# Layer 1's feed-forward: the tile that is multiplied in plain fp32 moves from the fourth up tile to the second down tile of each chunk

## The chip, the cores and the metric

The kernel runs on the 8 cores of one Trainium2 chip, the same program on each with its own data. The time is device microseconds of the slowest core; that of a kernel is the median of its runs.

## The reference, cut to what matters

A two-layer streaming encoder. Layer 1 ends with a convolutional feed-forward (fp32 throughout), which is where the change lies:

```python
def conv_ffn(h, buf, w_up, conv_w, conv_b, w_down):
    T = h.shape[1]
    u = h @ w_up                                        # 1024 -> 2 * 2816
    ue = jnp.concatenate([buf.astype(u.dtype), u], axis=1)
    c = ue[:, 0:T] * conv_w[0]
    for j in range(1, CONV_W):                          # CONV_W = 3
        c = c + ue[:, j:j + T] * conv_w[j]
    c = c + conv_b
    g, val = jnp.split(c, 2, axis=-1)
    y = (jax.nn.silu(g) * val) @ w_down                 # 2816 -> 1024
    return y, ue[:, -(CONV_W - 1):]
```

Then `x = x + y` and a final RMSNorm. Each core has 82 rows of x here (16 of its sample stream, 2 of halo, 64 of the prompt).

## The kernel before, in words

**Two ways to multiply.** Most products are made from parts: ScalarE (ACT) copies a weight tile into a rounded high part (`round_to`, L489, tile `w_hi`), VectorE (DVE) subtracts that from the raw tile for the low part (`rest_to`, L498, `w_lo`), the activations are split likewise, and TensorE (PE) adds three matmuls of type fp32r: high by high, high by low, low by high. A tile in the set `NATIVE` is not split; PE multiplies it as plain fp32, in one matmul instead of three. In the trace such a matmul leaves two records.

**Layer 1's feed-forward** (`ffn1_*`, L1901 to L2183) works in 11 chunks of 256 hidden columns. Chunk i has four up tiles (`UP1[i]`, each two of the eight 128-row blocks k of the input, by 512 columns) and two down tiles (`DN1[i]`, j = 0 and 1, each 128 hidden columns by 1024 outputs). All weights come as numbered tiles of 512 KB, in the order in which PE uses them: 118 to 121 are the up tiles of chunk 0, 122 to 125 of chunk 1, 126 to 129 of chunk 2, 130 and 131 the down tiles of chunk 0, 132 to 135 the up tiles of chunk 3, and so on: four up tiles, then two down tiles, to 183. In the kernel before, `NATIVE` holds the fourth up tile of each chunk: 121, 125, 129, 135, 141, ...

**Order on PE** (`ffn1_pe`): for each i up(i), then the first half of down(i-2), then the turn of chunk i (four transposes, L1943), then the second half of down(i-2). Turn 0 and turn 1 stand instead in the middle of up(1) and up(2), between k = 3 and k = 4 (L1925). A turn waits until ACT has copied the chunk's 82 rows out of PSUM (`up_rows`, L2011, semaphore `u_rows`); that copy waits for the whole of up(i).

**Order on ACT** (`ffn1_act`): the weight splits are placed by hand. `ahead(i, n)` is the tile n - 1 behind the first up tile of chunk i; `round_to(act, ahead(i, 12))` splits every tile up to it that is not split yet and not in `NATIVE`. In i = 0 this stands ahead of the copy of chunk 0:

```python
                round_to(act, ahead(i, (12, 10, 11)[min(i, 2)]))    # L1998
                ...
                    act.activation(US[i % 2][:, :], PS[0:N1, UB[i % 2], :], ACT.Copy, scale=RT[:, 2:3]).then_inc(u_rows, 1)
```

In each later round ACT also has `first_tap` (L2043: it copies the turned chunk out of PSUM as `up_cols`, L2051, then makes the first convolution tap, L2057), the SiLU, and the high part of the gated values (`gated_hi`, L2023). All engines work through their instructions in order: one that waits holds up what stands behind it.

**Order on DVE** (`ffn1_dve`, `last_chunk`): taps 2 and 3 (L2080), the product of gate and value (into `C4`, semaphore `y1_raw`), low parts of weights by the same `ahead` rule, and the low part of the gated values (`y1_lo`). Ahead of the chunks, at the end of `att_dve`, DVE splits tiles up to 122 (L1813) between the residual addition and the copy of the second half of x (`x_parts`, L1827), which feeds the split of x for k = 4 to 7 on ACT (L1717) and DVE (L1831). With the plain tile at k = 6 and 7, ACT also makes an unsplit scaled x for these two (`XCF`, L1716).

**Buffers.** `C4` (taps and gated values) is double; chunk c may write it anew when chunk c - 2 is through with it. Before the change that is when its gated values are split (`first_tap` waits `y1_lo`). `y_used(e, i)` (L1974) waits until PE has gone through both down tiles of chunk i. Raw tiles have 20 buffers; SP loads a tile when PE is through with the one 20 before it. High parts have 14.

**GpSimd (POOL)** keeps the convolution tails, and in the last chunk makes the first tap of the value half.

Of the kernel before, what the change touches and what calls it, by code (L numbers as in the profile page):

```python
# [19 lines left out]
ALU = mybir.AluOpType  # L20
# [7 lines left out]
KT = D // 128  # L28
# [17 lines left out]
N1 = E + CH  # L46
# [44 lines left out]
NATTC = A_SINK + KVH  # L91


NATIVE_UP = (3,)
NATIVE_K = [k for k in range(KT) if k // 2 in NATIVE_UP]
NATIVE = {_t + _j for _t in UP1 for _j in NATIVE_UP}


def slot_plan(slots, skip=frozenset()):
# [50 lines left out]
def build(nc, A, O):  # L150
    ctx = ExitStack()
    with ctx:
# [177 lines left out]
        C4 = [sb(f"conv_out1_{s}", [128, 4, N1]) for s in range(2)]  # L330
        Y1H = [sb(f"gated1_hi{s}", [128, 2, N1], F32R) for s in range(2)]
        Y1L = [sb(f"gated1_lo{s}", [128, 2, N1], F32R) for s in range(2)]
        XCF = sb("x_own_scaled", [128, len(NATIVE_K), N1])
        top[0] = max(top[0], att_end)
        assert top[0] <= y_end, top[0] - y_end
        top[0] = att_area
# [1314 lines left out]
        def att_act(act):  # L1651
            act.wait_ge(stat_full, 2)
            act.activation(RB[:, HIST:T], PS[:, GST, 0:N0], ACT.Ln, bias=EPSC[:, 0:1]).then_inc(log_ms, 1)
            act.wait_ge(log_ms, 3)
            act.activation(RB[:, HIST:T], RB[:, HIST:T], ACT.Exp, scale=-0.5).then_inc(rstd, 1)
            round_to(act, T_AQ + 7)

            act.wait_ge(rstd, 3)
            act.activation(RBQ[:, 0:SL], RB[:, HIST:HIST + SL], ACT.Copy, scale=HD ** -0.5)
            act.activation(RBQ[:, SL:N1], RB[:, HIST + OWN0:T], ACT.Copy, scale=HD ** -0.5).then_inc(rbq, 1)  # L1660
            act.wait_ge(late_free, L_KV + 1)
            act.wait_ge(q_zero, 1)
# [36 lines left out]
            att_exp(act, 4)  # L1699
            head_hi(act, 2)  # L1700
            head_hi(act, 3)
            att_exp(act, 5)
            att_cols(act, 4)
            round_to(act, T_AO + 6)
            att_cols(act, 5)
            head_hi(act, 4)
            round_to(act, T_AO + 7)
            head_hi(act, 5)
            round_to(act, T_F1 + 4)
            for k in range(KT):  # L1710
                c = VEC["ffn1"] + k
                if k == KT // 2:
                    round_to(act, T_F1 + 6)
                act.wait_ge(xc_done, k // 4 + 1)
                if k in NATIVE_K:
                    act.activation(XCF[:, NATIVE_K.index(k), :], XC[:, k, :], ACT.Copy, scale=NW[:, c:c + 1])  # L1716
                act.activation(XCH[:, k, :], XC[:, k, :], ACT.Copy, scale=NW[:, c:c + 1]).then_inc(xch, 1)  # L1717

        def twice(v):
# [192 lines left out]
        def up_rows(pe, i):  # L1912
            b = UB[i % 2]
            if i >= 2:
                pe.wait_ge(u_rows, i - 1)
            for k in range(KT):
                n = UP1[i] + k // 2
                if k % 2 == 0:
                    wait_tile(pe, n)
                if i == 0:  # L1920
                    if k == 2:
                        pe.wait_ge(x_rows, 2)
                        turn_rows(pe, XT, 1, 7, xc_full)
                    pe.wait_ge(xcl, KT + k + 1)
                if i in (1, 2) and k == KT // 2:  # L1925
                    turn_up(pe, i - 1)
                wc = slice(512 * (k % 2), 512 * (k % 2) + 512)
                if n in NATIVE:
                    mm = pe.matmul(PS[0:N1, b, :], XCF[:, NATIVE_K.index(k), :], WRAW[SLOT[n]][:, wc], start=k == 0,  # L1929
                                   stop=k == KT - 1)  # L1930
                else:
                    for a, (x, w) in enumerate(((XCH, WH), (XCH, WL), (XCL, WH))):
                        mm = pe.matmul(PS[0:N1, b, :], x[:, k, :], w[SLOT[n] if w is WL else HSLOT[n]][:, wc],  # L1933
                                       start=k == 0 and a == 0, stop=k == KT - 1 and a == 2)
                if k % 2:
                    mm.then_inc(tile_used, 1)

# [8 lines left out]
        def down_rows(pe, i, first, end):  # L1946
# [3 lines left out]
                for j in range(2):  # L1950
                    wait_tile(pe, DN1[i] + j)

            order = [(j, a, f) for j in range(2) for a in range(3) for f in range(2)]
            if last:
                order = [(j, a, f) for f in range(2) for j in range(2) for a in range(3)]
            for x, (j, a, f) in list(enumerate(order))[first:end]:

                if x == 0 or last and x == 3:
                    pe.wait_ge(y1_lo, i + j + 1)
                n = DN1[i] + j  # L1960
                y, w = ((Y1H, WH), (Y1H, WL), (Y1L, WH))[a]
                mm = pe.matmul(PS[0:N1, DB[f], :], y[i % 2][:, j, :],  # L1962
                               w[SLOT[n] if w is WL else HSLOT[n]][:, 512 * f:512 * f + 512],
                               start=i == 0 and j == 0 and a == 0, stop=last and j == 1 and a == 2)
                if x in ((8, 11) if last else (5, 11)):
                    mm.then_inc(tile_used, 1)
                if last and x == 5:
                    mm.then_inc(rows_half, 1)

        def u_full(e, i):  # L1970
# [15 lines left out]
        def ffn1_act(act):  # L1986
# [8 lines left out]
            for i in range(NCH + 2):  # L1995
# [16 lines left out]
                if 1 <= i <= NCH:  # L2012
# [3 lines left out]
                    if c >= 2:  # L2016
                        y_used(act, c - 2)

                    for b, blocks in enumerate((slice(0, 1), slice(1, 2)) if c == NCH - 1 else (slice(0, 2),)):
                        if b == 1:  # L2020
                            silu_block(act, b)
                        act.wait_ge(y1_raw, c + b + 1)
                        act.activation(Y1H[c % 2][:, blocks, :], C4[c % 2][:, blocks, :], ACT.Copy).then_inc(y1_hi, 1)  # L2023
                    round_to(act, ahead(i, 14))

            load_table(act, ACT.Ln)
# [16 lines left out]
        def first_tap(act, c):  # L2043
# [3 lines left out]
            if c >= 2:  # L2047
                act.wait_ge(tails1, c - 1)
                act.wait_ge(convb, 4 * (c - 1))
                act.wait_ge(y1_lo, c - 1)  # L2050
            act.activation(U4[s][:, :, 2:2 + N1], PS[:, TB[s], 0:4 * N1].rearrange("p (j t) -> p j t", j=4), ACT.Copy)\  # L2051
                .then_inc(u_cols, 1)
            act.wait_ge(u_cols, c + 1)
# [29 lines left out]
        def last_chunk(v):  # L2083
# [15 lines left out]
                v.wait_ge(silub, c + b + 1)  # L2099
                v.tensor_tensor(C4[s][:, b, :], C4[s][:, b, :], C4[s][:, 2 + b, :], ALU.mult).then_inc(y1_raw, 1)  # L2100

            def low(b):
                v.wait_ge(y1_hi, c + b + 1)
                v.tensor_tensor(Y1L[s][:, b, :], C4[s][:, b, :], f32(Y1H[s][:, b, :]), ALU.subtract).then_inc(y1_lo, 1)

            taps(0)
            product(0)
            taps(1)
            low(0)
            product(1)  # L2110
            low(1)

        def ffn1_dve(v):
            v.wait_ge(rstd, 4)
# [2 lines left out]
            for i in range(NCH + 2):  # L2117
                if 1 <= i <= NCH:
# [13 lines left out]
                    v.tensor_tensor(C4[s][:, 0:2, :], C4[s][:, 0:2, :], C4[s][:, 2:4, :], ALU.mult).then_inc(y1_raw, 1)  # L2132
                    rest_to(v, NTILES if c == NCH - 2 else ahead(i, 10 if i > 1 else 8))
                    v.wait_ge(y1_hi, c + 1)
                    v.tensor_tensor(Y1L[s][:, :, :], C4[s][:, 0:2, :], f32(Y1H[s][:, :, :]), ALU.subtract).then_inc(y1_lo, 1)
                rest_to(v, ahead(i, (10, 10, 12)[min(i, 2)]))
            v.wait_ge(x_sum, 1)
            for f in range(2):
# [25 lines left out]
        def ffn1_pool(pool):  # L2164
            ffn1_state(pool, 0)
            for c in range(NCH):
# [223 lines left out]
```

## Time and profile before

| | |
|---|---|
| median of 3 runs | 555.08 us |
| profiled execution | 554.84 us; slowest core (core 7) span 553.2 us |
| spans of the 8 cores | 550.5 to 553.2 us |
| busy on core 7 | PE 535.9 us (97%), DVE 425.8 (77%), ACT 353.7 (64%), POOL 148.6 (27%) |
| layer 1's feed-forward on PE | 443.9 to 546.7 us |

All times below are us from the start of core 7's span. The share of busy time is an average over the stages; the order of work at the start and at the end of the stage is read from the timelines, and the chain of waits names what set the end.

### The profile page before, as it was taken

To read this page: it belongs to the slowest core of one execution; us is meant where nothing else is said; L and a number is where in the kernel's file an instruction comes from. 1 tells how busy PE (TensorE), PEld (TensorE's weight loads), DVE (VectorE), ACT (ScalarE), POOL (GpSimd) and SP (SyncE) were. 2 spreads that over 40 slices of the span, in tenths; PEclk is the share of its full clock that TensorE was granted. 3 is DMA by queue.
4 is the path that set the end of the run, shared out by engine and by line. 5 is a ranking of instruction groups with operands and counts; after the bars stand their busy time and mean duration, and the time that the engine had idled before them with its cause. 6 is when DMAs were issued, how large, how long until landed. Compare 5 with 4: busy or idle time off the path is not lost.

```text
span 553.2 us, 11948 instructions; the slowest of 8 cores (550.5 to 553.2 us)
## 1 busy us (share of the span) xinstructions
PE 535.9 (97%) x3713; PEld 478.8 (87%) x3713; DVE 425.8 (77%) x735; ACT 353.7 (64%) x637; POOL 148.6 (27%) x270
## 2 busy tenths in 40 slices
PE   7999999999999999999999999999998989999995
PEld 6999999999999999999999999999977645565652
DVE  3867836797896749999999995178676668988994
ACT  5666733553456667776667764277566699988874
POOL 2000600422300324555555540021360001423321
PEclk8999999999999999999999999999999999999998
DMA  7956532202130898554555444565669999999801
GB/s 191 325 178 198 171 109 77 77 1 78 49 116 30 244 330 294 163 185 160 187 158 187 140 160 148 171 210 174 192 181 290 294 313 333 329 330 334 303 2 31
DMA packets 30926, 102.92 MB, mean 186 GB/s; under 512 B 3814, under 2 KB 6298, under 8 KB 30864
## 3 DMA queue, kind: packets, MB, share of 16 engines
q1 hardware_dynamic: 29744, 100.52, 56.8%
q0 software_dynamic: 656, 1.29, 1.0%
q8 instruction: 31, 0.51, 0.4%
q10 hardware_dynamic: 464, 0.35, 0.3%
q14 instruction: 31, 0.25, 0.2%
HBM read 100.30 MB, written 1.95 MB: 185 GB/s over the span
## 4 chain that ended last, share of the span: by engine, by line
PE 84%; ACT 4%; DVE 4%; issue 3%; DMA 2%; SPq 2%; ACTq 0%; DVEq 0%
PE ps L516 35%; PE ps L1291 12%; PE ps L687 9%; PE ps L1933 6%; PE ps L1962 5%; PE ps L1229 3%; PE ps L1929 2%; DVE w_lo L498 2%; PE ps L1466 2%; ACT w_hi L489 2%; DMA w_raw<-in_w_tiles 2%; PE ps L728 1%; PE ps L758 1%; SPq L535 1%; PE ps L705 1%
## 5 line engine op out<-in xcount | busy, mean ns | idle before, releaser
L498 DVE TENSOR_TENSOR w_lo<-w_raw,w_hi 128x1024 fp32r<-128x1024 f32 (+1 forms) x173 | 204.9, 1214 | 13.1 <-ACT w_hi L489 12.9
L489 ACT ACTIVATE w_hi<-w_raw 128x1024 fp32r<-128x1024 f32 (+1 forms) x173 | 173.3, 1036 | 9.2 <-PE ps L516 4.7
L516 PE MATMUL ps<-x_act_hi,w_hi 128*128 128x274 f32 x488 | 142.8, 293 | 1.0 <-DVE x_act_lo L1360 1.0
L516 PE MATMUL ps<-x_act_lo,w_hi 128*128 128x274 f32 x488 | 141.7, 290 | 0.0
L516 PE MATMUL ps<-x_act_hi,w_lo 128*128 128x274 f32 x488 | 141.5, 290 | 0.0
L516 PEld LDWEIGHTS ps<-x_act_hi,w_hi 128*128 128x128 f32 x488 | 92.0, 188 | 1.3 <-issue 1.1
L516 PEld LDWEIGHTS ps<-x_act_lo,w_hi 128*128 128x128 f32 x488 | 92.5, 190 | 0.1
L516 PEld LDWEIGHTS ps<-x_act_hi,w_lo 128*128 128x128 f32 x488 | 92.1, 189 | 0.0
L1291 PE MATMUL ps<-gated_hi,w_hi 128*128 128x274 f32 x176 | 51.0, 290 | 0.0
L1291 PE MATMUL ps<-gated_lo,w_hi 128*128 128x274 f32 x176 | 51.0, 290 | 0.0
L1291 PE MATMUL ps<-gated_hi,w_lo 128*128 128x274 f32 x176 | 51.0, 290 | 0.0
L1425 POOL COPY up_cols<-conv_state 128x2 f32<-128x2 f32 x44 | 44.4, 1009 | 24.4 <-DVE conv_out L1369 24.4
L1369 DVE SCALAR_TENSOR_TENSOR conv_out<-up_cols,conv_taps,conv_out 128x274 f32<-128x274 f32 x88 | 44.0, 500 | 4.9 <-DVE conv_out L1369 0.5
L1324 ACT ACTIVATE conv_out<-up_cols,conv_taps 128x274 f32<-128x274 f32 x44 | 27.2, 617 | 13.3 <-DVE up_cols L1389 12.7
L1291 PEld LDWEIGHTS ps<-gated_lo,w_hi 128*128 128x128 f32 x176 | 33.3, 189 | 0.0
L1291 PEld LDWEIGHTS ps<-gated_hi,w_hi 128*128 128x128 f32 x176 | 33.2, 189 | 0.0
L1291 PEld LDWEIGHTS ps<-gated_hi,w_lo 128*128 128x128 f32 x176 | 33.2, 189 | 0.0
L2178 POOL COPY conv_tails<-up_cols 128x8 f32<-128x8 f32 x11 | 5.9, 537 | 99.1 <-ACT up_cols L2051 99.1
L1933 PE MATMUL ps<-w_hi,x_own_hi 128*82 128x512 f32 x66 | 27.0, 409 | 0.5 <-DVE x_own_lo L1831 0.5
L1427 POOL COPY conv_tails<-up_cols 128x2 f32<-128x2 f32 x44 | 15.0, 342 | 44.1 <-DVE up_cols L1389 44.1
L1214 ACT ACTIVATE squares<-x_act 128x274 f32<-128x274 f32 x16 | 6.8, 425 | 30.7 <-DVE x_act L1206 30.6
L1933 PE MATMUL ps<-w_lo,x_own_hi 128*82 128x512 f32 x66 | 26.0, 394 | 0.0
(332 smaller groups left out, 1184.7 us busy)
## 6 DMA issues: line engine op xcount, KB each, us to landing
w_raw<-in_w_tiles SPq DMA_DIRECT2D x176, 512.0 KB, 6.6
w_raw<-in_w_tiles SPq DMA_DIRECT2D x8, 384.0 KB, 3.2
x_act<-in_x_act SPq DMA_DIRECT2D x8, 137.0 KB, 4.4
x_hist<-in_x_hist SPq DMA_DIRECT2D x6, 127.0 KB, 6.8
consts<-in_consts SPq DMA_DIRECT2D x1, 731.0 KB, 11.7
sample_state<-in_state_gla SPq DMA_DIRECT2D x1, 512.0 KB, 6.3
out_gla_p<-prompt_state_new SPq DMA_DIRECT2D x1, 512.0 KB, 3.2
out_gla_s<-sample_state_new SPq DMA_DIRECT2D x1, 512.0 KB, 3.8
```

Of the source, the lines that this page charges most:

```text
L489: act.activation(WH[HSLOT[m]][:, 0:width(m)], WRAW[SLOT[m]][:, 0:width(m)], ACT.Copy).then_inc(w_hi, 1)
L498: v.tensor_tensor(WL[SLOT[m]][:, 0:w], WRAW[SLOT[m]][:, 0:w], f32(WH[HSLOT[m]][:, 0:w]), ALU.subtract)\
L516: mm = pe.matmul(out, w[SLOT[n] if w is WL else HSLOT[n]][:, c], x[:, k, cols], start=k == 0 and a == 0, stop=k == KT - 1 and a == 2)
L687: mm = pe.matmul(PS[:, 6 + i % 2, 0:part_n(p)], w[SLOT[t] if w is WL else HSLOT[t]][:, c:c + 128], x[:, k, :], start=k == 0 and a == 0, st ...
L1229: mm = pe.matmul(PS[:, late_bank(L_WO + m), 0:N0], w[SLOT[n] if w is WL else HSLOT[n]][:, c], o[:, k, :], start=k == 0 and x == 0, stop=k ...
L1291: mm = pe.matmul(PS[:, late_bank(L_DN + m), 0:N0], w[SLOT[n] if w is WL else HSLOT[n]][:, c], y[:, k, :], start=k == 0 and a == 0, stop=k ...
L1324: act.activation(CB[t % 4][:, :], U[t % 2][:, 0:N0], ACT.Identity, scale=CWT[:, 0, 0, c:c + 1], bias=CWT[:, 0, 3, c:c + 1]).then_inc(tap0, 1)
L1369: v.scalar_tensor_tensor(out=CB[t % 4][:, :], in0=U[t % 2][:, j:j + N0], scalar=CWT[:, 0, j, c:c + 1], in1=CB[t % 4][:, :], op0=ALU.mult, ...
L1425: pool.tensor_copy(U[t % 2][:, 0:2], STC[:, 0, c, :]).then_inc(st_set, 1)
L1427: pool.tensor_copy(TLC[:, 0, c, 0:2], U[t % 2][:, N0:N0 + 2])
L1933: mm = pe.matmul(PS[0:N1, b, :], x[:, k, :], w[SLOT[n] if w is WL else HSLOT[n]][:, wc], start=k == 0 and a == 0, stop=k == KT - 1 and a == 2)
L1962: mm = pe.matmul(PS[0:N1, DB[f], :], y[i % 2][:, j, :], w[SLOT[n] if w is WL else HSLOT[n]][:, 512 * f:512 * f + 512], start=i == 0 and j ...
```

## The change

Each chunk's second down tile (j = 1) becomes the `NATIVE` one: 131, 137, 143, ..., 183. All four up tiles are split. For j = 1 the gated values in `C4` are used as they are, so only block 0 is split into `Y1H` and `Y1L`, and `XCF` goes. PE's down order is now three products of j = 0 for both halves f of the outputs, then two plain matmuls of j = 1; they read `C4`, so `first_tap` of chunk c, and POOL's first tap in the last chunk, wait `y_used(c - 2)` in place of `y1_lo`. `down_rows(i, 0, 6)` and `(6, 12)` still name the two halves: now six fp32r matmuls and two plain ones.

```diff
-NATIVE_UP = (3,)
-NATIVE_K = [k for k in range(KT) if k // 2 in NATIVE_UP]
-NATIVE = {_t + _j for _t in UP1 for _j in NATIVE_UP}
+NATIVE = {_t + 1 for _t in DN1}
...
-        XCF = sb("x_own_scaled", [128, len(NATIVE_K), N1])
...
-                if k in NATIVE_K:
-                    act.activation(XCF[:, NATIVE_K.index(k), :], XC[:, k, :], ACT.Copy, scale=NW[:, c:c + 1])
                 act.activation(XCH[:, k, :], XC[:, k, :], ACT.Copy, scale=NW[:, c:c + 1]).then_inc(xch, 1)
...
-                if n in NATIVE:
-                    mm = pe.matmul(PS[0:N1, b, :], XCF[:, NATIVE_K.index(k), :], WRAW[SLOT[n]][:, wc], start=k == 0,
-                                   stop=k == KT - 1)
-                else:
-                    for a, (x, w) in enumerate(((XCH, WH), (XCH, WL), (XCL, WH))):
...
+                for a, (x, w) in enumerate(((XCH, WH), (XCH, WL), (XCL, WH))):
...
-            order = [(j, a, f) for j in range(2) for a in range(3) for f in range(2)]
+            products = ((0, 0), (0, 1), (0, 2), (1, None))
+            order = [(j, a, f) for j, a in products for f in range(2)]
             if last:
-                order = [(j, a, f) for f in range(2) for j in range(2) for a in range(3)]
+                order = [(j, a, f) for f in range(2) for j, a in products]
             for x, (j, a, f) in list(enumerate(order))[first:end]:
-                if x == 0 or last and x == 3:
-                    pe.wait_ge(y1_lo, i + j + 1)
+                if x == 0:
+                    pe.wait_ge(y1_lo, i + 1)
+                if x == (3 if last else 6):
+                    pe.wait_ge(y1_raw, i + 2 if last else i + 1)
...
+                if j:
+                    mm = pe.matmul(PS[0:N1, DB[f], :], C4[i % 2][:, 1, :], WRAW[SLOT[n]][:, fc], start=False, stop=last)
+                else:
...
-                if x in ((8, 11) if last else (5, 11)):
+                if x in ((6, 7) if last else (5, 7)):
                     mm.then_inc(tile_used, 1)
-                if last and x == 5:
+                if last and x == 3:
                     mm.then_inc(rows_half, 1)
...
-                    for b, blocks in enumerate((slice(0, 1), slice(1, 2)) if c == NCH - 1 else (slice(0, 2),)):
-                        if b == 1:
-                            silu_block(act, b)
-                        act.wait_ge(y1_raw, c + b + 1)
-                        act.activation(Y1H[c % 2][:, blocks, :], C4[c % 2][:, blocks, :], ACT.Copy).then_inc(y1_hi, 1)
+                    act.wait_ge(y1_raw, c + 1)
+                    act.activation(Y1H[c % 2][:, 0, :], C4[c % 2][:, 0, :], ACT.Copy).then_inc(y1_hi, 1)
+                    if c == NCH - 1:
+                        silu_block(act, 1)
...
                 act.wait_ge(convb, 4 * (c - 1))
-                act.wait_ge(y1_lo, c - 1)
+                y_used(act, c - 2)
...
             taps(0)
             product(0)
             taps(1)
-            low(0)
+            low()
             product(1)
-            low(1)
...
-                    v.tensor_tensor(Y1L[s][:, :, :], C4[s][:, 0:2, :], f32(Y1H[s][:, :, :]), ALU.subtract).then_inc(y1_lo, 1)
+                    v.tensor_tensor(Y1L[s][:, 0, :], C4[s][:, 0, :], f32(Y1H[s][:, 0, :]), ALU.subtract).then_inc(y1_lo, 1)
...
                 if c == NCH - 1:
-                    pool.wait_ge(y1_lo, c - 1)
+                    y_used(pool, c - 2)
```

## Rows read from the trace of the kernel before

**Rows 1.** Busy time by stretch, core 7: stretch, length, engines, clock, DMA share, GB/s
```profile
8.00:10.00 2.00, 0.27 (x3) 0.08 (x1) 0.00 (x0) 0.92 (x2) 0.95 (x2) 1.00 1.03 263
10.00:12.00 2.00, 1.38 (x6) 1.23 (x7) 1.67 (x3) 1.90 (x4) 0.26 (x1) 0.66 0.97 216
12.00:14.00 2.00, 2.00 (x11) 2.00 (x11) 2.00 (x5) 2.00 (x6) 0.00 (x0) 0.50 0.94 255
...
453.00:456.00 3.00, 1.56 (x11) 0.87 (x10) 2.02 (x2) 3.00 (x5) 0.00 (x0) 1.00 1.00 340
...
480.00:500.00 20.00, 20.00 (x86) 11.92 (x85) 18.54 (x34) 17.72 (x31) 8.23 (x9) 1.00 1.00 332
```

**Rows 2.** Waits of SP's queue over the whole span: total, times, longest
```profile
SPq L445 <- PE ps L1933: 29.7, 26, 2.9
```

**Rows 3.** Chain that ended last, one chunk of the steady stretch: start, length, what
```profile
504.55 4.17 PE ps L1933 x18
508.73 1.72 PE ps L1929 x4
510.44 1.39 PE ps L1962 x6
511.84 0.29 PE ps L1943 x4
```

**Rows 4.** Timeline of DVE at the start: start, length, instruction, count
```profile
445.01 1.22 DVE L498 TENSOR_TENSOR w_lo<-w_raw,w_hi 128x1024 fp32r<-128x1024 f32 x1
446.15 0.49 DVE L1827 COPY x_own<-ps 128x328 f32<-128x328 f32 x1
```

**Rows 5.** Timeline of ACT at the start, with idle time and its releaser
```profile
446.73 0.62 ACT L1717 ACTIVATE x_own_hi<-x_own,vectors 128x82 fp32r<-128x82 f32 x2 [0.74 <-DVE x_own L1827]
447.25 0.35 ACT L1716 ACTIVATE x_own_scaled<-x_own,vectors 128x82 f32<-128x82 f32 x1
...
451.51 2.94 ACT L489 ACTIVATE w_hi<-w_raw 128x1024 fp32r<-128x1024 f32 x3
454.35 0.67 ACT L2011 ACTIVATE up_rows<-ps,rstd_rows 82x512 f32<-82x512 f32 x1
...
456.82 0.42 ACT L2051 ACTIVATE up_cols<-ps 128x328 f32<-128x328 f32 x1
...
460.31 0.67 ACT L2011 ACTIVATE up_rows<-ps,rstd_rows 82x512 f32<-82x512 f32 x1
...
461.11 2.95 ACT L489 ACTIVATE w_hi<-w_raw 128x1024 fp32r<-128x1024 f32 x3
...
465.93 0.67 ACT L2011 ACTIVATE up_rows<-ps,rstd_rows 82x512 f32<-82x512 f32 x1
```

**Rows 6.** Timeline of PE at the start, with idle time and its releaser
```profile
447.64 0.43 PE L1933 MATMUL ps<-w_hi,x_own_hi 128*82 128x512 f32 x1 [0.49 <-DVE x_own_lo L1831]
...
455.16 0.47 PE L1943 MATMUL ps<-consts,up_rows 82*128 82x82 f32 x4 [1.44 <-ACT up_rows L2011]
...
461.77 0.47 PE L1943 MATMUL ps<-consts,up_rows 82*128 82x82 f32 x4 [0.28 <-DVE w_lo L498]
...
466.85 0.47 PE L1943 MATMUL ps<-consts,up_rows 82*128 82x82 f32 x4
```

**Rows 7.** Timeline of ACT in the steady stretch
```profile
510.60 0.68 ACT L2011 ACTIVATE up_rows<-ps,rstd_rows 82x512 f32<-82x512 f32 x1 [1.10 <-PE ps L1929]
```

**Rows 8.** Timelines of PE, ACT and DVE in the last chunk
```profile
538.62 0.45 PE L1943 MATMUL ps<-consts,up_rows 82*128 82x82 f32 x4
539.33 0.45 ACT L2051 ACTIVATE up_cols<-ps 128x328 f32<-128x328 f32 x1 [0.87 <-PE ps L1943]
542.94 0.24 DVE L2104 TENSOR_TENSOR gated_lo<-conv_out,gated_hi 128x82 fp32r<-128x82 f32 x1
546.79 0.68 DVE L2144 TENSOR_TENSOR y_rows<-x_rows,ps 82x512 f32<-82x512 f32 x1 [0.72 <-PE ps L1962]
```

**Rows 9.** Chain that ended last, PE's final stretch
```profile
544.38 2.31 PE ps L1962 x9
```

More of the change, by code:

```diff
@@ L1927, in up_rows @@
                 wc = slice(512 * (k % 2), 512 * (k % 2) + 512)
-                if n in NATIVE:
-                    mm = pe.matmul(PS[0:N1, b, :], XCF[:, NATIVE_K.index(k), :], WRAW[SLOT[n]][:, wc], start=k == 0,
-                                   stop=k == KT - 1)
-                else:
-                    for a, (x, w) in enumerate(((XCH, WH), (XCH, WL), (XCL, WH))):
-                        mm = pe.matmul(PS[0:N1, b, :], x[:, k, :], w[SLOT[n] if w is WL else HSLOT[n]][:, wc],
-                                       start=k == 0 and a == 0, stop=k == KT - 1 and a == 2)
+                for a, (x, w) in enumerate(((XCH, WH), (XCH, WL), (XCL, WH))):
+                    mm = pe.matmul(PS[0:N1, b, :], x[:, k, :], w[SLOT[n] if w is WL else HSLOT[n]][:, wc],
+                                   start=k == 0 and a == 0, stop=k == KT - 1 and a == 2)
                 if k % 2:
@@ L1951, in down_rows @@
                     wait_tile(pe, DN1[i] + j)
-            order = [(j, a, f) for j in range(2) for a in range(3) for f in range(2)]
+            products = ((0, 0), (0, 1), (0, 2), (1, None))
+            order = [(j, a, f) for j, a in products for f in range(2)]
             if last:
-                order = [(j, a, f) for f in range(2) for j in range(2) for a in range(3)]
+                order = [(j, a, f) for f in range(2) for j, a in products]
             for x, (j, a, f) in list(enumerate(order))[first:end]:
-                if x == 0 or last and x == 3:
-                    pe.wait_ge(y1_lo, i + j + 1)
+                if x == 0:
+                    pe.wait_ge(y1_lo, i + 1)
+                if x == (3 if last else 6):
+                    pe.wait_ge(y1_raw, i + 2 if last else i + 1)
                 n = DN1[i] + j
[L1961 to L1964, printed above, removed]
-                if x in ((8, 11) if last else (5, 11)):
+                fc = slice(512 * f, 512 * f + 512)
+                if j:
+                    mm = pe.matmul(PS[0:N1, DB[f], :], C4[i % 2][:, 1, :], WRAW[SLOT[n]][:, fc], start=False, stop=last)
+                else:
+                    y, w = ((Y1H, WH), (Y1H, WL), (Y1L, WH))[a]
+                    mm = pe.matmul(PS[0:N1, DB[f], :], y[i % 2][:, 0, :], w[SLOT[n] if w is WL else HSLOT[n]][:, fc],
+                                   start=i == 0 and a == 0, stop=False)
+                if x in ((6, 7) if last else (5, 7)):
                     mm.then_inc(tile_used, 1)
-                if last and x == 5:
+                if last and x == 3:
                     mm.then_inc(rows_half, 1)
@@ L2100, in product, with low @@
                 v.tensor_tensor(C4[s][:, b, :], C4[s][:, b, :], C4[s][:, 2 + b, :], ALU.mult).then_inc(y1_raw, 1)
-            def low(b):
-                v.wait_ge(y1_hi, c + b + 1)
-                v.tensor_tensor(Y1L[s][:, b, :], C4[s][:, b, :], f32(Y1H[s][:, b, :]), ALU.subtract).then_inc(y1_lo, 1)
+            def low():
+                v.wait_ge(y1_hi, c + 1)
+                v.tensor_tensor(Y1L[s][:, 0, :], C4[s][:, 0, :], f32(Y1H[s][:, 0, :]), ALU.subtract).then_inc(y1_lo, 1)
             taps(0)
@@ L2134, in ffn1_dve @@
                     v.wait_ge(y1_hi, c + 1)
-                    v.tensor_tensor(Y1L[s][:, :, :], C4[s][:, 0:2, :], f32(Y1H[s][:, :, :]), ALU.subtract).then_inc(y1_lo, 1)
+                    v.tensor_tensor(Y1L[s][:, 0, :], C4[s][:, 0, :], f32(Y1H[s][:, 0, :]), ALU.subtract).then_inc(y1_lo, 1)
                 rest_to(v, ahead(i, (10, 10, 12)[min(i, 2)]))
```

## The prediction

> **What bounds the kernel now.** I read the busy times by stretch first. From 480 to 500 us PE is busy for 20.00 of 20.00 us, with DVE at 18.54 and ACT at 17.72 [rows 1]; the DMA share stands at 1.00 there too, so the second view was SP's waits: SP waits for PE to free raw buffers (L1933 alone 26 times, 29.7 us) [rows 2], so weights are ahead of PE and bandwidth does not set the pace. In the chain of waits a steady chunk is PE alone: 18 fp32r matmuls in 4.17 us (0.232 each), the two plain fp32 matmuls of the up tile in 1.72 (0.86 each, against 0.695 for three fp32r), six down matmuls in 1.39, the turn in 0.29, six more [rows 3], together 8.96 us. A stretch in which PE never waits cannot give back lateness: whatever the start of the stage loses reaches the end, and the timelines of the start and of the last chunk must be read closely. At the start PE waited 0.49 for x's low parts, 1.44 for ACT's copy of chunk 0, 0.28 for a weight's low part [rows 6].
>
> **Steady chunks: nothing.** PE's work per chunk was 18 + 12 fp32r matmuls and two plain ones; it becomes 24 + 6 and two. From one turn to the end of the next up it was 1.39 + 4.17 + 1.72 = 7.28 and becomes 1.72 + 24 x 0.232 = 7.29. ACT and DVE split five of six tiles as before, with half the gated values. What moves is ACT's order: between `first_tap` and the chunk's copy it now splits three tiles, not two, and none behind the SiLU, where a split had covered the wait for the product. ACT waited 1.10 us for PE ahead of that copy [rows 7]; the wait for the product that now shows behind the SiLU comes out of it, at most the 0.95 of the split that covered it. I take half, 0.5, since the product is one short DVE instruction. The new wait of `first_tap` for down(c-2) ends 1.72 us behind the turn; ACT then still has its SiLU, gated high part and two splits to do (0.947 each: 451.51 to 454.35 for three [rows 5]), so it is met about when ACT comes. Margin left on the copy: 0.6 us, 0.15 at the least. One price has no row: what PE pays to switch between plain and fp32r work. A chunk has one switch fewer. Bounds: 0, and a gain of the whole turn, 0.29 a chunk; a loss is excluded by the count. I take 0, since a plain matmul's 0.86 is even below four fp32r pitches (0.93).
>
> **The start: +2.4 us.** This is the largest term.
> 1. DVE splits tile 121 now too, ahead of x's second copy: 1.14 us (445.01 to 446.15 [rows 4]). The copy comes at 447.29, and what follows it on ACT is 1.14 later, less the two dropped `XCF` copies of 0.26 (446.73 to 447.25 for two instructions [rows 5]): +0.62. PE's k = 4 starts at 448.78 instead of 447.64 [rows 6]. ACT's own extra split of 121 falls into idle time ahead of the first x copy and costs nothing; without that idle time it would cost 0.95.
> 2. Ahead of the copy of chunk 0, ACT splits tiles up to 129. With 125 and 129 plain, that was 126, 127, 128; now it is 125 to 129: two more, 1.89. The copy moves from 454.35 to 454.35 + 0.62 + 1.89 = 456.87, so +2.52. Queued behind it on ACT are all later splits and taps; PE waits for it in turn 0, which starts 0.81 behind the copy (455.16 against 454.35): 457.68. PE is done with up(1), k = 3, at 448.78 + 8 x 0.695 = 454.34, so its wait of 1.44 becomes 3.2 us.
> 3. Then ACT has one split fewer (130, not 130 and 131): `up_cols` of chunk 0 comes at 458.40 against 456.82, +1.58, and the copy of chunk 1 at 461.89 against 460.31 [rows 5]. PE ends up(1) at 457.95 + 4 x 0.695 = 460.73, so ACT is the later. Turn 1 starts at about 463.55, behind the four k of up(2); tile 128's low part, which it waited for at 461.77 before [rows 6], comes 1.58 later like the taps ahead of it on DVE, at 463.35, in time.
> 4. Then ACT has one split more: 133 to 136 instead of 133, 134, 136. The copy of chunk 2 moves from 465.93 to 468.45, +2.52. PE could have used it at 466.58 (end of up(2)) + 1.39 = 467.97 and has to wait for turn 2 until 468.45 + 0.81 = 469.26, against 466.85 [rows 6]: +2.4.
> 5. From there the copies keep up: that of chunk 3 would be ready at 474.77 + 2.4, with PE's up(3) ending 2.4 later as well. No later wait grows, and none gives anything back.
>
> The bounds of this term: 1.8, the lateness at turn 1, if turn 2 finds its copy in time; 2.9, if the 0.5 that ACT loses behind the SiLU already bites in chunk 3.
>
> **The last chunk: +1.5 us.** `first_tap` of chunk 10 waited for the turn alone: turn at 538.62, `up_cols` at 539.33 [rows 8]. Now it waits for the end of down(8), the turn's 0.29 and two plain matmuls later, 540.63; a last record outlasts its pitch by some 0.12, and a signal takes 0.14 (copy ended 454.35 + 0.67, turn 455.16 [rows 5, 6]), so `up_cols` starts at 540.89: +1.56, and so do ACT's and POOL's taps, DVE's taps, the SiLU, the product and the low part of block 0, which ended at 542.94 + 0.24 [rows 8] and will end at 544.74. PE, through with down(9) at 543.7, idles until 544.89. Then it has 3 x 0.232 + 0.86 + 3 x 0.232 + 0.86 = 3.11 us instead of what was left of its old order; the plain matmul's operand (product 1) is ready at 545.1, in time. PE ends at 548.0 plus about 0.2 for the last record, and DVE's second sum starts at 548.30 against 546.79 [rows 8]: +1.5. What is saved (high and low part of block 1, DVE's split of 183, the waits of 0.2 us before) lies ahead of or beside this chain. It was PE's final nine matmuls, 544.38 to 546.69 [rows 9], that set the end; now the late tap does. Bounds: 0.3, the lengthening of down(8) alone (1.72 against 1.39), if the tap hides; 1.7, if the signal takes the 0.26 that it took behind the turn (538.62 + 0.45 to 539.33).
>
> **Sum.** 2.4 + 1.5 = 3.9 us on the profiled 554.84 (span 553.2 and 1.6 around it): 558.7. The profiled execution lies 0.24 under the median of 555.08, so I predict 559.0, slower by 0.7%.
>
> **Rivals.**
> *The clock drops in the new wait.* PE is idle for 3.2 us before turn 0. Rows: after 8 to 10 us, where PE was busy 0.27 of 2.00, the granted clock read 0.66, then 0.50 (1.2 of 2.4 GHz), which took 0.34 x 2 + 0.50 x 2 = 1.7 us of full-speed work away; from 453 to 456, with 1.56 of 3.00 busy, it stayed at 1.00 [rows 1]. The new gap lies nearer to the first. Price: at most those 1.7 us again, on up(1) and up(2), of which 0.85 lies under ACT's lateness (461.89 against the end of up(1), 460.73 + 0.31): 0 to +0.9, so 559.0 to 559.9. The Trainium skill, page "TensorE: Matmul & The Clock Gate", section "The HAM clock gate", holds that the slow clock is the default and only sustained work releases it, so that an idle engine falls back; by that rule this rival would be the forecast, 559.5. The trace agrees for 8 to 14 us, and does not show it for the shorter gap.
> *Chunk after chunk late.* If ACT's margin of 0.6 is not there, each of the nine chunks 2 to 10 pays; 0.3 each, the third of a split, is 2.7 us: 561.7. For: DVE at 93% and ACT's new order. Against: ACT's 1.10 of slack.
> *One term only.* If either the start's copy or the last tap is covered after all, 556.5 to 557.5.
> *Not slower.* One mechanism could undo it: fewer switches between plain and fp32r work on PE, now that the plain pair stands right behind the turn. It pays in all nine steady chunks and decides from 3.9 / 9 = 0.43 us a chunk; the rows allow 0.29, which gives 559.0 - 2.6 = 556.4, and show none: so 555 or less only if the turn itself hides more.
> *Not doing what it says* would be the plain matmuls at another price from `C4`; they have the same shapes as in [rows 3], so I fold it into the last two.
>
> **How the numbers follow.** Chances: forecast 0.45, clock 0.28, chunk after chunk 0.10, one term 0.10, not slower 0.05, something else far above 0.02. The likeliest is 559.0. The range reaches from 556.6 (one term; both lower bounds together, 1.8 + 0.3, give 557.2) to 561.5 (both upper bounds, 2.9 + 1.7, and the clock's 0.9 give 560.6; the rest is the cheaper half of the lateness in each chunk). It leaves out the dearer half of that rival, the not-slower one, and a few hundredths of the others. About 2% is what a measurement of this kernel can tell from no change, and that is 11 us; none of the cases reaches it but the remainder and an extreme of the chunk-after-chunk one: faster 0.01, same 0.95, slower 0.04.
>
> **What would show it.** ACT: five splits in a row ahead of the first copy of up rows, which starts near 456.9; PE's wait for turn 0 at 3.2 us, for turn 2 at 1.1 or so; the granted clock behind turn 0. Steady chunks at 8.96 us with ACT still waiting for PE ahead of its copy. In the last chunk, `up_cols` more than 2 us behind the turn, its releaser a down matmul, and PE idle for about 1.2 us before down(10). The prediction is wrong if turn 2 starts less than 1.5 us later than before, if chunks differ from 8.96 by over 0.1, or if the last sum starts no later against turn 10.

## The result, and the profile after

The kernel after takes 560.64 us (median of 6 runs), the kernel before 555.25 in the same comparison: ratio 1.0099, 95% interval 1.0087 to 1.0111, so slower by 1.0%, within 2%. 559.0 was predicted, with 556.6 to 561.5 around it. The profiled execution took 560.74; its slowest core is again core 7.

On two of the chips used below the granted clock stayed low on some or all cores in runs of every kernel, the one before too; from those chips I take positions in the trace and the spans of cores 0 to 3, no ratios.

The first page of after, its span and PE's and DVE's busy time:

```profile
span 558.8 us, 11952 instructions; the slowest of 8 cores (554.3 to 558.8 us)
...
PE 536.2 (96%) x3713; PEld 479.2 (86%) x3713; DVE 424.9 (76%) x734; ACT 353.4 (63%) x634; POOL 147.7 (26%) x270
```

PE's busy time grew by 0.3 us and its span by 5.6: the loss is waiting. To see where, I measure every core from its own first matmul of up(0) (on core 7 at 443.88 before and 445.02 after, within the 440.4 to 445.0 that the cores spread over):

| us | before | predicted | after, core 7 | after, cores 1 and 6 |
|---|---|---|---|---|
| k = 4 of up(0) | 3.76 | 4.90 | 5.00 | |
| copy of chunk 0 | 10.47 | 12.99 | 13.10 | 13.10 |
| turn 0 | 11.28 | 13.80 | 13.91 | 13.91 |
| copy of chunk 1 | 16.43 | 18.01 | 18.81 | 19.91 |
| turn 1 | 17.89 | 19.67 | 21.32 | 22.67 |
| copy of chunk 2 | 22.05 | 24.57 | 25.33 | 26.42 |
| turn 2 | 22.97 | 25.38 | 26.25 | 27.34 |
| turn 2 to turn 10 | 71.77 | 71.77 | 71.60 | 71.58 to 71.63 |
| turn 10 to the last sum | 8.17 | 9.68 | 9.52 | 9.51 |

Core 7's 5.6 us are 1.14 ahead of the stage, 3.28 at the start, -0.17 in the steady chunks, 1.35 at the end. The 1.14 is not a cost of the change: up(0) begins at 442.6 on the mean of the eight cores before and at 442.4 after, and the slowest core happened to be the one that began last. Within the stage core 7 lost 4.46, and cores 1 and 6 lost 5.5.

**The start.** ACT's timeline of after, to be held against [rows 5]:

```profile
453.38 4.83 ACT L486 ACTIVATE w_hi<-w_raw 128x1024 fp32r<-128x1024 f32 x5
458.12 0.67 ACT L2008 ACTIVATE up_rows<-ps,rstd_rows 82x512 f32<-82x512 f32 x1
...
463.83 0.69 ACT L2008 ACTIVATE up_rows<-ps,rstd_rows 82x512 f32<-82x512 f32 x1 [0.59 <-PE ps L1924]
...
470.35 0.67 ACT L2008 ACTIVATE up_rows<-ps,rstd_rows 82x512 f32<-82x512 f32 x1
```

Five splits stand ahead of the first copy. PE's turns, against [rows 6]:

```profile
455.38 0.39 PE L1924 MATMUL ps<-w_hi,x_own_lo 128*82 128x512 f32 x1
458.93 0.47 PE L1934 MATMUL ps<-consts,up_rows 82*128 82x82 f32 x4 [3.16 <-ACT up_rows L2008]
...
466.34 0.45 PE L1934 MATMUL ps<-consts,up_rows 82*128 82x82 f32 x4
...
471.27 0.47 PE L1934 MATMUL ps<-consts,up_rows 82*128 82x82 f32 x4 [0.33 <-ACT up_rows L2008]
```

PE waits 3.16 us for turn 0. Then ACT's second copy waits 0.59 for PE, which the prediction did not have: PE had become the slower of the two. Busy time and clock by stretch say why (columns as in [rows 1]):

```profile
455.00:457.00 2.00, 0.77 (x4) 0.20 (x2) 2.00 (x3) 2.00 (x3) 0.00 (x0) 1.00 1.02 307
457.00:459.00 2.00, 0.07 (x1) 0.10 (x2) 1.02 (x1) 2.00 (x4) 0.00 (x0) 1.00 0.98 311
459.00:461.00 2.00, 2.00 (x10) 1.33 (x11) 0.23 (x1) 1.85 (x5) 0.44 (x3) 0.68 0.99 404
461.00:463.00 2.00, 2.00 (x6) 1.23 (x5) 1.78 (x9) 1.76 (x5) 0.00 (x0) 0.50 0.64 211
463.00:465.00 2.00, 2.00 (x10) 1.26 (x9) 2.00 (x3) 1.41 (x4) 0.00 (x0) 0.97 0.85 250
```

Behind the wait PE is busy for 2.00 of 2.00 us but issues 6 matmuls instead of 10: the granted clock stands at 0.50, 1.2 of 2.4 GHz. This happened on all eight cores. On cores 1 and 6 it stayed low for about twice as long; core 1, whose turn 0 is at 456.01:

```profile
455.00:457.00 2.00, 0.99 (x5) 0.87 (x6) 0.11 (x1) 1.93 (x4) 0.00 (x0) 0.62 0.96 303
457.00:459.00 2.00, 2.00 (x6) 1.28 (x5) 0.92 (x4) 1.83 (x5) 0.44 (x3) 0.50 0.85 307
459.00:461.00 2.00, 2.00 (x6) 1.16 (x5) 1.83 (x7) 1.29 (x2) 0.00 (x0) 0.50 0.34 72
461.00:463.00 2.00, 2.00 (x8) 1.24 (x7) 1.79 (x3) 0.99 (x3) 0.00 (x0) 0.68 0.59 236
```

**The steady chunks.** One chunk in the chain of waits (start, length, what), against [rows 3]:

```profile
489.33 0.29 PE ps L1934 x4
489.62 1.72 PE ps L1957 x4
491.34 5.57 PE ps L1924 x24
496.91 1.38 PE ps L1960 x6
```

8.96 us, and PE never waits. The chunk's two plain matmuls (L1957) cost the same 0.86 each from `C4` as they did from the scaled x.

**The last chunk.** Timelines of PE, ACT and DVE, against [rows 8]:

```profile
542.87 0.45 PE L1934 MATMUL ps<-consts,up_rows 82*128 82x82 f32 x4
...
548.97 0.43 PE L1960 MATMUL ps<-w_hi,gated_hi 128*82 128x512 f32 x1 [0.83 <-DVE gated_lo L2100]
...
545.13 0.44 ACT L2047 ACTIVATE up_cols<-ps 128x328 f32<-128x328 f32 x1 [2.50 <-PE ps L1957]
...
548.58 0.24 DVE L2100 TENSOR_TENSOR gated_lo<-conv_out,gated_hi 128x82 fp32r<-128x82 f32 x1
...
552.39 0.68 DVE L2139 TENSOR_TENSOR y_rows<-x_rows,ps 82x512 f32<-82x512 f32 x1 [0.87 <-PE ps L1957]
```

`up_cols` comes 2.26 us behind turn 10 (0.71 before), released by a plain down matmul, and PE idles ahead of the last down.

### The profile page after: what moved, and what is told of

It reads as the page before. It is cut to its first block, busy times and chain, and to the rows that moved or that the text cites. A ratio compares the mean times of both kernels' runs of the same rounds, so it can differ in the third digit from the quotient of the medians.

```text
span 558.8 us, 11952 instructions; the slowest of 8 cores (554.3 to 558.8 us)
## 1 busy us (share of the span) xinstructions
PE 536.2 (96%) x3713; PEld 479.2 (86%) x3713; DVE 424.9 (76%) x734; ACT 353.4 (63%) x634; POOL 147.7 (26%) x270
## 4 chain that ended last, share of the span: by engine, by line
PE 86%; ACT 4%; DVE 3%; issue 3%; DMA 3%; ACTq 0%; DVEq 0%; SPq 0%
PE ps L513 35%; PE ps L1288 12%; PE ps L1924 9%; PE ps L684 8%; PE ps L1957 3%; PE ps L1960 2%; PE ps L1226 2%; PE ps L1463 2%; ACT w_hi L486 2%; PE ps L557 2%; DMA x_hist<-in_x_hist 2%; DVE w_lo L495 1%; DMA w_raw<-in_w_tiles 1%; PE ps L725 1%; PE ps L755 1%
## 5 line engine op out<-in xcount | busy, mean ns | idle before, releaser
L1924 PE MATMUL ps<-w_hi,x_own_hi 128*82 128x512 f32 x88 | 38.7, 440 | 1.7 <-DVE x_own_lo L1826 1.7
L1924 PE MATMUL ps<-w_hi,x_own_lo 128*82 128x512 f32 x88 | 35.3, 401 | 0.0
L1924 PE MATMUL ps<-w_lo,x_own_hi 128*82 128x512 f32 x88 | 35.1, 399 | 0.0
L2173 POOL COPY conv_tails<-up_cols 128x8 f32<-128x8 f32 x11 | 7.1, 647 | 102.1 <-ACT up_cols L2047 102.1
```

## The experiments

The theory after the result: the start loses because ACT's copies stand behind more splits, the clock adds to it because of the long wait ahead of turn 0, and the end loses because chunk 10 waits for down(8). The rivals: something else in the start (the clock alone; DVE's extra split ahead of x alone), an end set by the plain matmuls themselves, or a third cause.

### Three splits ahead of copy 0 instead of five

```diff
-                round_to(act, ahead(i, (12, 10, 11)[min(i, 2)]))
+                round_to(act, ahead(i, (10, 10, 11)[min(i, 2)]))
```

> The changed kernel, with ACT's splits ahead of the copy of chunk 0 ending at tile 127 instead of 129 (three splits instead of five); 128 and 129 follow behind the copy. All of the work and its sum are unchanged. Positions are us from the first up matmul of the stage; the changed kernel had turn 0 at 13.91 on all cores, turn 2 at 26.25 on most and 27.34 on two, 560.64 us in all. Theory (ACT's lateness comes from the sum of its splits, and the clock drop from the long gap comes on top): turn 0 near 12.0 after a PE wait of about 1.3, the granted clock stays at 1.00 behind it, turn 2 at 25.4 (before's 22.97 + 2.4) on all cores alike, 559.0 us or somewhat more. Rival 1 (the clock adds nothing, ACT's sum is all): turn 2 stays at 26.25, 560.6. Rival 2 (the five splits ahead of the first copy are the whole lateness): turn 2 at 24.3 or less, 558.5 or less.

Measured: 559.88 us, ratio 1.0080 (1.0068 to 1.0092). PE's turns on core 0, whose up(0) starts at 444.10:

```profile
456.11 0.47 PE L1934 MATMUL ps<-consts,up_rows 82*128 82x82 f32 x4 [1.26 <-ACT up_rows L2008]
...
463.68 0.47 PE L1934 MATMUL ps<-consts,up_rows 82*128 82x82 f32 x4 [1.53 <-DVE w_lo L495]
...
469.63 0.47 PE L1934 MATMUL ps<-consts,up_rows 82*128 82x82 f32 x4 [1.30 <-ACT up_rows L2008]
```

The long wait is cut in three, and on no core did the clock fall here. Turn 2 still comes at 25.53, 2.56 behind before. So the order of the splits alone makes that much, the +2.4 of the prediction; the clock, in the kernel after, adds 0.72 (26.25) on six cores and 1.81 (27.34) on two. It is the position that decides here: the time lies halfway between the theory's 559.0 and the first rival's 560.6, and 0.8 above the 559.1 that the positions add up to; the core that ended last, 3, had also begun last (444.85).

### The long wait alone, in the kernel before

```diff
-                round_to(act, ahead(i, (12, 10, 11)[min(i, 2)]))
+                round_to(act, ahead(i, (14, 10, 11)[min(i, 2)]))
```

> The kernel before, with ACT's splits ahead of the copy of chunk 0 going on to tile 131 (five splits instead of three); the two come out of the next round, so no work is added. The kernel before had turn 0 at 11.28 and turn 2 at 22.97 from the first up matmul. Theory (a gap of some 3 us on PE drops the clock, and the half-speed stretch delays the later copies): PE waits 3.3 us, turn 0 at 13.2, granted clock at 0.50 behind it, turn 2 at 24.5 to 25.1, 556.8 to 557.4 us. Rival (only the order of ACT counts): turn 0 at 13.2, clock 1.00, copy of chunk 1 late by 0.95, turn 2 at 23.9, 556.2 us. If ACT's sum alone counted and the gap were free, 555.3.

Measured: 558.1 us, ratio 1.0046 (1.0033 to 1.0060). All cores wait 3.3 us for turn 0. On cores 0 and 7 the clock holds and turn 2 comes at 24.1 (+1.2); on five it comes at 25.7 to 25.8, on core 2 at 26.8 (+3.8). The stretch behind turn 0 on core 0, then on core 1:

```profile
457.80:459.80 2.00, 2.00 (x7) 0.88 (x6) 1.79 (x9) 1.77 (x4) 0.00 (x0) 1.00 0.98 291
```

```profile
458.20:460.20 2.00, 2.00 (x5) 0.92 (x4) 1.79 (x9) 1.76 (x5) 0.00 (x0) 0.61 0.94 315
```

The kernel before, its plain up tiles in place, loses its clock to the same wait on six of eight cores: the fall belongs to the wait, not to the place of the fp32 tile. The time was 0.7 us over the expected 556.8 to 557.4, which had priced the fall too low, as the prediction had.

### One of DVE's two splits, that of 122, put behind the second copy of x

```diff
-            rest_to(v, T_F1 + 4)
+            rest_to(v, T_F1 + 3)
             x_parts(v, 1)
```

> The changed kernel, with DVE's low part of tile 122 moved behind the second copy of x, so that again one split stands ahead of that copy and not two. Theory (the copy's lateness of 1.14 on DVE passes to ACT's split of x, and to every later copy): PE's wait ahead of k = 4 back from 1.69 to 0.5, turn 0 at 12.7, the gap ahead of it still 3.2 with the clock at 0.50 behind it, turn 2 at 25.0 on most cores, 559.4 us. Rival (PE waits for ACT's splits anyhow, so the x copy does not matter): turn 0 stays at 13.9, turn 2 at 26.25, 560.6 us.

Measured: 558.82 us, ratio 1.0063 (1.0043 to 1.0084). The split of 121 stays ahead of that copy, so that one stands there, as in the kernel before. Copy 0 comes at 11.96 instead of 13.10, turn 2 at 25.11 instead of 26.25: a split is worth 1.14, as in [rows 4]. PE still waits 3.13 for turn 0, and the clock fell on seven cores of eight. Turns and one stretch behind turn 0 on core 1 (up(0) from 442.79), then on core 2 (from 441.12), where it held:

```profile
455.56 0.47 PE L1934 MATMUL ps<-consts,up_rows 82*128 82x82 f32 x4 [3.13 <-ACT up_rows L2008]
462.99 0.45 PE L1934 MATMUL ps<-consts,up_rows 82*128 82x82 f32 x4
467.90 0.47 PE L1934 MATMUL ps<-consts,up_rows 82*128 82x82 f32 x4 [0.30 <-ACT up_rows L2008]
...
457.40:459.40 2.00, 2.00 (x6) 1.21 (x5) 1.89 (x8) 1.77 (x5) 0.00 (x0) 0.50 1.07 346
```

```profile
453.89 0.47 PE L1934 MATMUL ps<-consts,up_rows 82*128 82x82 f32 x4 [3.13 <-ACT up_rows L2008]
459.76 0.45 PE L1934 MATMUL ps<-consts,up_rows 82*128 82x82 f32 x4
465.52 0.48 PE L1934 MATMUL ps<-consts,up_rows 82*128 82x82 f32 x4 [1.14 <-ACT up_rows L2008]
...
455.70:457.70 2.00, 2.00 (x11) 1.26 (x10) 1.89 (x8) 1.77 (x5) 0.00 (x0) 1.00 1.01 301
```

One run, one order of work, with and without the fall: it costs 1.56 at turn 1 (20.20 against 18.64) and 0.71 at turn 2 (25.11 against 24.40), since the core that kept its clock then waits 1.14 for ACT's copy. 0.85 of the fall lies under ACT's lateness, the very amount that the prediction had set off. Core 2's 24.40 and the split's 1.14 make 25.54, so the kernel after would have turn 2 there if its clock held, as the run with three splits first found (25.53).

### A third buffer for chunk 10

```diff
+        C4.append(sb("conv_out1_2", [128, 4, N1]))
...
-                y_used(act, c - 2)
+                if c < NCH - 1:
+                    y_used(act, c - 2)
...
-                if c == NCH - 1:
-                    y_used(pool, c - 2)
```

Chunk 10 then uses `C4[2]` throughout. Beside the other two buffers there was no room for a third, so it lies behind `up_rows`.

> The kernel after, but chunk 10 writes its conv outputs and gated values into a third buffer, so its first taps and ACT's copy of up columns wait for the turn alone again and not for the second down tile of chunk 8. Theory: up_cols comes 0.7 us behind turn 10 (2.26 in the kernel after), PE no longer idles 0.83 ahead of the last down, and the last sum comes about 8.5 behind turn 10 (9.52 after, 8.15 before; what is left of the lateness is that the plain pairs of down(8) and down(9) take 0.33 longer each than three fp32r each). Median 559.6. Rival (the tail is longer because the plain pair of the last down is itself the longer end of the chain): last sum still 9.2 or more behind turn 10, median 560.3 or more. Turns 0 to 2 stay at 13.9, 21.3 and 26.3 behind the first up matmul.

Measured on the first of the two chips with a low clock, so in positions, on core 3 (turn 10 at 540.45), ACT, PE and DVE:

```profile
541.10 0.45 ACT L2054 ACTIVATE up_cols<-ps 128x328 f32<-128x328 f32 x1 [0.87 <-PE ps L1936]
...
545.16 0.79 PE L1962 MATMUL ps<-w_hi,gated_hi 128*82 128x512 f32 x1
...
548.93 0.68 DVE L2146 TENSOR_TENSOR y_rows<-x_rows,ps 82x512 f32<-82x512 f32 x1 [0.87 <-PE ps L1959]
```

`up_cols` is back at 0.65 behind the turn, PE no longer idles, and the last sum comes at 8.48: 1.04 of the end's 1.35 was the wait for down(8). The 0.3 left is no longer the wait: PE is busy for 8.38 of those 8.48 us, where it was for 7.82 of 8.17 before.

### As many splits ahead as before, and both causes out

In this numbering three tiles (125 to 127) are split ahead of copy 0 here, 130 right ahead of copy 1, and DVE's 122 behind the copy of x:

```diff
-                round_to(act, ahead(i, (12, 10, 11)[min(i, 2)]))
+                round_to(act, ahead(i, (10, 8, 9)[min(i, 2)]))
...
-                    round_to(act, ahead(i, 14))
+                    round_to(act, ahead(i, 13))
...
-            round_to(act, ahead(i, 12 if i > 1 else 11))
+            round_to(act, ahead(i, 10 if i > 1 else 9))
...
-            rest_to(v, T_F1 + 4)
+            rest_to(v, T_F1 + 3)
```

DVE's three counts are set anew to suit, by one or two tiles each. Alone:

> The kernel after, with the counts of tiles ahead lowered so that ACT and DVE split as many tiles ahead of each copy of up rows as in the kernel before. Theory: copy 0 comes at about 10.0 behind the first up matmul (13.1 after, 10.5 before), turn 0 at about 10.8 with a PE wait of 0.9, no fall of the clock behind it, turn 2 at 22.3 to 23.0 (26.25 after, 22.97 before), and the time is 555.9 to 556.6: of the loss only the tail's 1.35 is left. Rival (the longer lookahead was needed): PE waits for the low parts of tiles, chunks take over 8.96 us, and the time stays at 558 or more.

With the third buffer:

> Both at once: the counts of tiles ahead lowered and the third buffer for chunk 10. Theory: the two causes add up, so turn 2 at 22.3 to 23.0 and the last sum at about 8.5 behind turn 10; the time is 554.9 to 555.6, level with the kernel before. Rival (there is a third cause, in the steady chunks or elsewhere): still 556.5 or more.

Measured on the same chip as the buffer alone: turn 0 at 10.88 with a wait of 1.23, turn 2 at 22.51, last sum 9.5 behind turn 10 without and 8.47 with the buffer. Median over the runs of the slowest of cores 0 to 3: before 554.8, buffer alone 559.3, order alone 555.1, both 554.3. A repeat of the two ran on the second of these chips:

> The kernel after with the counts of tiles ahead lowered, once more, on a chip without a slow die. Theory: turn 0 at 10.9 and turn 2 at 22.5 behind the first up matmul on every core, up_cols still 2.26 and the last sum still 9.5 behind turn 10. The start then loses nothing (-0.45 against before), the tail 1.35: 555.5 to 556.5. Rival (the start's lateness comes back in the steady chunks, or the time had another cause): 558 or more.

> The same with the third buffer for chunk 10, once more. Theory: turn 2 at 22.5, last sum at 8.5 behind turn 10; start -0.45, steady chunks -0.15, tail +0.33 against before: 554.5 to 555.5, level with the kernel before. Rival (a third cause): 556.5 or more.

The positions were the same there (turn 2 at 22.34 to 22.51, last sum 9.5 and 8.5), the times 572.81 and 571.55 beside 571.65 for before. A last pair ran on another chip, and there the times can be compared:

> The kernel after with the splits ahead of each copy as many as before and the third buffer for chunk 10, on another chip. Theory: turn 2 at 22.5 behind the first up matmul and the last sum at 8.5 behind turn 10, as on the chips seen, and chunks at 8.95 us where the clock stays up: 554.5 to 555.5, level with the kernel before. Rival (a third cause): 556.5 or more.

Measured: 555.72 us, ratio 1.0007 (0.9998 to 1.0016). All that PE waits for between the first up matmul and the last sum, on core 2 (engine, line, cause, total, times, longest):

```profile
PE ps L1936 <- ACT up_rows L2014: 2.2, 2, 1.2
PE ps L1926 <- DVE x_own_lo L1828: 0.6, 1, 0.6
```

Against the kernel after, turn 2 is 3.74 earlier and the last sum 1.04 nearer to turn 10; that is 4.8, and the medians, of two chips, differ by 4.9. No third cause shows: PE waits for nothing else in the stage, and the time is that of before within the interval, which leaves room for 0.1 us less to 0.9 more. The positions (turn 2 0.46 earlier, the steady chunks 0.2 shorter, the end 0.3 longer) add up to 0.35 less. So with both out, the fp32 tile in its new place costs nothing and brings nothing that can be measured.

### Still fewer splits ahead of the copies

```diff
-                round_to(act, ahead(i, (10, 8, 9)[min(i, 2)]))
+                round_to(act, ahead(i, (8, 8, 7, 8)[min(i, 3)]))
...
-                    round_to(act, ahead(i, 13))
+                    round_to(act, ahead(i, 11 if i == 1 else 13))
...
-            round_to(act, ahead(i, 10 if i > 1 else 9))
+            round_to(act, ahead(i, 10 if i > 1 else 8))
```

The base is the kernel with both causes out; one count of DVE's, in round 2, goes from 9 to 7 as well. (The tile numbers in the first text below are two above this document's: 130, 133 and 134 are meant.)

> The same as the kernel with fewer tiles ahead and the third buffer, with still fewer splits ahead of the copies of up rows: one ahead of copy 0 instead of three (in that run PE waited 1.24 us for copy 0 and 1.01 for copy 2), tile 132 behind copy 1, tiles 135 and 136 behind copy 2, one ahead of copy 3. Theory (the place of the splits in ACT's order is what sets the start): turn 0 at about 9.7 (10.9), turn 1 at 15.9 (16.9), turn 2 at 21.2 (22.5), and the time 1.0 to 1.3 us under that of the kernel with the third buffer and the same order as before: 553.3 to 554.3. Rival (ACT has no slack that could take the postponed splits): the copy of chunk 3 or 4 is late instead, turn 10 is where it was, and the time is the same as that kernel's or above.

> The same with still fewer splits ahead of the copies of up rows, on another chip. On the chip seen turn 2 came at 21.17 (22.51) as expected, and the eight chunks behind it took 1.1 to 1.8 us longer with PE busy throughout and the granted clock at 0.81 in more of the stretches. Theory: where the clock stays up over the steady chunks, nothing is given back: turn 2 to turn 10 at 71.6, and 553.3 to 554.3. Rival (an earlier start is given back by the clock here too, or by a late copy of chunk 3): turn 2 to turn 10 at 72.5 or more, and a time like that of the kernel with both causes out.

Measured: turn 2 at 21.17 on both chips (21.01 on two cores of the first), 1.34 earlier, as expected. On the first chip, core 0 gave it all back between turn 2 and turn 10 (79.33 against 77.57). That stretch in the kernel with both causes out, then in this one:

```profile
467.30:544.87 77.57, 77.57 (x304) 46.52 (x305) 63.20 (x126) 61.25 (x105) 20.55 (x24) 0.89 0.74 247
```

```profile
462.56:541.89 79.33, 79.05 (x305) 47.15 (x305) 65.25 (x125) 62.23 (x107) 19.50 (x24) 0.87 0.76 247
```

PE waits 0.28 more; the rest goes with the lower granted clock, and what lowered that these runs do not show.

On the second chip: 555.04 us, ratio 0.9999 (0.9984 to 1.0014). The rival holds there too, but at another place than it named, and with the clock at 1.00: PE's turns of chunks 3 to 9 come every 8.95 us without a wait, and turn 10 waits 0.75. PE, then ACT:

```profile
526.44 0.45 PE L1936 MATMUL ps<-consts,up_rows 82*128 82x82 f32 x4
536.30 0.48 PE L1936 MATMUL ps<-consts,up_rows 82*128 82x82 f32 x4 [0.75 <-ACT up_rows L2014]
...
534.18 0.34 ACT L2077 ACTIVATE conv_out<-conv_out 128x164 f32<-128x164 f32 x1 [1.97 <-DVE conv_out L2083]
534.43 1.04 ACT L488 ACTIVATE w_hi<-w_raw 128x1024 fp32r<-128x1024 f32 x1
535.38 0.67 ACT L2014 ACTIVATE up_rows<-ps,rstd_rows 82x512 f32<-82x512 f32 x1
```

In the last rounds the SiLU stands ahead of the copy, and the split that I had moved now stands between them, behind a SiLU that waits 1.97 for DVE; in the kernel with both causes out it stood ahead of the SiLU. So the 0.9 that turn 10 had lost again (72.47 us behind turn 2 against 71.57) went to one split in one chunk. A count of 9 in that round should put it back; no run shows it.

### No plain tile in every second chunk, in the kernel before

```diff
-NATIVE = {_t + _j for _t in UP1 for _j in NATIVE_UP}
+NATIVE = {_t + _j for _i, _t in enumerate(UP1) for _j in NATIVE_UP if _i < 3 or _i % 2 == 0}
```

> The kernel before, but in chunks 3, 5, 7 and 9 the fourth up tile is split like the others (no plain tile). Theory: a plain tile costs PE 0.33 us more than three fp32r matmuls for each of its two k, so 4 x 0.33 = 1.3 us less on PE; ACT and DVE get one split more (0.95 and 1.14) in each of these chunks, which their slack of about 1.1 and 1.0 a chunk takes. Time 553.9. Rival: DVE (93% busy in a steady chunk) or ACT becomes the bound in these chunks, PE waits for the low part of the extra tile, and nothing is won or up to 2 us are lost: 555 to 557.

Measured on the chip of the buffer alone: median of the slowest of cores 0 to 3 at 556.6 against 554.8 for before. PE's waits for ACT's copies on core 2:

```profile
PE ps L1943 <- ACT up_rows L2011: 2.9, 3, 1.4
```

Three waits, 2.9 us in all, where before had one of 1.4; the first new one is at turn 2, whose copy came a split later (22.99 against 22.05). The rival holds: a saving on PE that makes ACT the later is no saving.

## Why the prediction was right, and where it missed

**Right: the lateness that a steady stretch never gives back.** The forecast rested on PE's unbroken chunks [rows 3]. Turn 2 to turn 10 took 71.60 against 71.77, so what start and end lost is what the kernel lost. Plain and fp32r work trade at no price (the switches: 0 taken, 0.02 a chunk measured), and ACT's wait for PE ahead of its steady copy fell from 1.10 [rows 7] to about 0.5, with 0.5 of new waiting for the product, half of the bound as taken. The rivals "chunk after chunk late", "one term only" and "not slower" are out by the table.

**Right: the start's order.** Steps 1 and 2 came out as counted: k = 4 at +1.24 (+1.14), copy 0 and turn 0 at +2.63 (+2.52), the wait at 3.16 (3.2). The +2.4 for turn 2 measured +2.56 in the run with three splits first, where the clock held. With the measured -0.17 and 1.35 that makes 3.7 us, 559.0 on top of 555.25, for a kernel whose clock holds; the run with three splits first took 559.88.

**Missed: the clock, in steps 3 and 4.** They assumed full speed behind turn 0, and the likeliest case with them; the rival with 0.28 was what happened, on every core. The Trainium skill, page "TensorE: Matmul & The Clock Gate", section "The HAM clock gate", calls the slow clock the default that an idle engine falls back to, and the trace agrees: 0.68 and 0.50 behind the wait of 3.16. The prediction had read the rows in this sense, "nearer to the first", the one with the fall; the row in which the clock held, from 453 to 456, had 1.44 us of idleness [rows 1], less than half of the new wait. It gave the rival 0.28 all the same, and the forecast a full clock: the weight was wrong, not the reading.

**Missed: its size.** The rival's bound of +0.9 took over the 1.7 us that the fall early in the kernel had cost [rows 1]. At turn 1 the fall cost 1.65 on core 7 (21.32 against 19.67) but 3.0 on cores 1 and 6; with about 0.85 of it under ACT's lateness, 0.9 and 2.0 are left at turn 2 against the 25.38 of step 4. So the bound was about right for six cores and half of what two cores paid. Why 560.64 lies above the rival's 559.9 too is shown in part: in the profiled execution the slowest core, 7, had the shorter fall and lost 4.46 in the stage, less than the rival's 4.8, but it had begun the stage 1.14 later than core 7 before. Which of the two, a long fall or a late beginning, set the other executions is not shown. That the time lies within the range is in part luck: its upper end holds, beside this 0.9, lateness at the start, at the end and in each chunk that did not come.

**Right but for 0.2: the end.** `up_cols` at 2.26 behind turn 10 (2.27 predicted), the last sum at +1.35 (+1.5). PE idled 0.83, not 1.2: taps, SiLU and low part were through 5.95 behind the turn rather than 6.12, and PE left down(9) later.

## What to carry to other kernels

When tiles change from unsplit to split near the start of a stage, count again what stands ahead of the first hand-over on the splitting engine: a count of "tiles ahead" that skipped the unsplit ones now means more work, and here two more splits ahead of one copy, and one more ahead of x, cost most of the loss. A wait on TensorE is to be priced with the clock behind it, on the worst core. And where an operand stops being copied, its buffer is held until its last reader: look at the last round, where nothing covers that.

## What the runs showed of the hardware that I had not expected

After waits of 3.1 to 3.4 us with full clock before them, the clock fell on 8, 7 and 6 of 8 cores in three kernels, and on all six cores of the kernel with the third buffer that met such a wait; core 2 of the run with 122 moved held it through 3.13, and cores 0 and 7 of the kernel before with the long wait through 3.34 and 3.37, waits as long as those behind which the others fell. After waits of 1.2 to 1.6 (the runs with three splits first and with both causes out) it fell on none. Where it fell, the price at turn 1 had two sizes, about 1.6 and 2.6 to 3.0 us, and where it was the larger the clock had stood at 0.50 for about twice as long.

On one chip, whose mean granted clock was below full in the steady chunks of every kernel traced there, an earlier start gained core 0 nothing: its mean from turn 2 to turn 10 was 0.87 where it had been 0.89. That the earlier start caused this is not shown.
